# A top-2-of-8 expert layer: token rows through a DRAM table with indirect DMAs, and inner steps of 1024 columns

**Trace summary.** The page is one execution under the profiler, slowest core; times in us unless marked ns, Lnnn a source line. Parts: engine busy times, 40 slices in busy tenths (PEclk is TensorE's granted clock), DMA queues, the critical chain, the costliest instruction groups (busy, mean ns, idle before and its releaser), DMA issues.

```text
span 1601.5 us, 22240 instructions
## 1 busy us (share of the span) xinstructions
PE 1535.1 (96%) x8142; PEld 1311.9 (82%) x8143; DVE 1211.8 (76%) x1029; ACT 1000.8 (62%) x839; POOL 22.6 (1%) x30
## 2 busy tenths in 40 slices
PE   6999989999899979999999999999999999999995
PEld 6898789999787768888888888888888888887884
DVE  4579764544633578888889889889888888888886
ACT  3565533433355347777777777777777777776773
POOL 2000100000000000000000000000000000000000
PEclk9999999999999989999999999999999999999998
DMA  9533365564533239999999999999998998998991
GB/s 329 164 130 119 118 204 205 183 204 163 184 132 106 79 124 357 377 342 340 374 342 338 380 349 338 372 367 321 371 372 312 372 372 319 374 371 298 369 370 50
DMA packets 196386, 440.10 MB, mean 275 GB/s; under 512 B 7007, under 2 KB 29599, under 8 KB 196352
## 3 DMA queue, kind: packets, MB, share of 16 engines
q1 hardware_dynamic: 193904, 431.39, 75.2%
q0 software_dynamic: 2448, 8.23, 1.8%
HBM read 438.48 MB, written 1.11 MB: 274 GB/s over the span
## 4 chain that ended last, share of the span: by engine, by line
PE 81%; DVE 9%; issue 5%; ACT 3%; DMA 1%; DVEq 0%; ACTq 0%; SPq 0%
PE ps L1304 79%; DVE w_lo L779 3%; PE ps L1739 1%; ACT w_hi L496 1%; DVE arena L1235 1%; DMA raw<-in_even_w_in_dram 1%; ACT t_hi L719 1%; DVE stat L848 1%; DVE xn L856 1%; PE ps L1396 0%; DVE xn L863 0%; DVE xn L876 0%; ACT L719 0%; DVE t_lo L785 0%; DVE aT_lo L1098 0%
## 5 line engine op out<-in xcount | busy, mean ns | idle before, releaser
L779 DVE TENSOR_TENSOR w_lo<-raw,w_hi 128x2048 fp32r<-128x2048 f32 x408 | 925.4, 2288 | 191.3 <-ACT w_hi L496 191.3
L496 ACT ACTIVATE w_hi<-raw 128x2048 fp32r<-128x2048 f32 x408 | 781.1, 1917 | 213.1 <-PE ps L1304 207.5
L1304 PE MATMUL ps<-w_hi,t_hi 128*128 128x512 f32 x1096 | 436.1, 398 | 8.4 <-ACT arena L512 2.9
L1304 PE MATMUL ps<-w_hi,t_lo 128*128 128x512 f32 x1096 | 428.6, 391 | 0.0
L1304 PE MATMUL ps<-w_lo,t_hi 128*128 128x512 f32 x1096 | 428.0, 390 | 0.0
L1304 PEld LDWEIGHTS ps<-w_hi,t_hi 128*128 128x128 f32 x1096 | 206.8, 189 | 53.2 <-issue 5.1
L1304 PEld LDWEIGHTS ps<-w_hi,t_lo 128*128 128x128 f32 x1096 | 206.6, 188 | 44.4
L1304 PEld LDWEIGHTS ps<-w_lo,t_hi 128*128 128x128 f32 x1096 | 207.1, 189 | 40.5
L1304 PE MATMUL ps<-t_hi,w_hi 128*128 128x256 f32 x672 | 193.9, 289 | 6.6 <-DVE w_lo L986 3.1
L1304 PE MATMUL ps<-w_hi,aT_hi 128*128 128x512 f32 x496 | 193.8, 391 | 0.0
L1304 PE MATMUL ps<-w_hi,aT_lo 128*128 128x512 f32 x496 | 193.2, 389 | 0.0
(11 more groups left out here) (210 smaller groups left out, 964.8 us busy)
## 6 DMA issues: line engine op xcount, KB each, us to landing
raw<-in_moe_w_in_dram SPq DMA_DIRECT2D x224, 1024.0 KB, 7.1
raw<-in_moe_w_down_dram SPq DMA_DIRECT2D x112, 1024.0 KB, 7.3
raw<-in_ffn_w_in_dram SPq DMA_DIRECT2D x22, 1024.0 KB, 5.4
raw<-in_even_w_in_dram SPq DMA_DIRECT2D x17, 1024.0 KB, 10.8
raw<-in_odd_w_qkv_dram SPq DMA_DIRECT2D x12, 1024.0 KB, 5.1
raw<-in_ffn_w_down_dram SPq DMA_DIRECT2D x11, 1024.0 KB, 4.9
raw<-in_even_w_out_dram SPq DMA_DIRECT2D x6, 1024.0 KB, 5.1
raw<-in_odd_w_out_dram SPq DMA_DIRECT2D x4, 1024.0 KB, 4.8
```

What stands on the lines that cost most here:

```text
L496: act.activation(w_hi[:, n % CUT, :], raw[:, n % RAW, :], ACT.Copy).then_inc(hi_done, 1)
L779: dve.tensor_tensor(w_lo[:, n % CUT, :], raw[:, n % RAW, :], w_hi[:, n % CUT, :].bitcast(F32), ALU.subtract).then_inc(lo_done, 1)
L1304: return pe.matmul(o, a, b, start=start, stop=True, skip_group_check=True)
```

**Timings so far.**

- median of 3 runs: 1603.1 us (1603.04 to 1605.42)
- profiled execution, its time and its span: 1603.26 us, 1601.5 us
- PE, DVE, ACT busy over the span: 96%, 76%, 62%
- 800 to 1000 us (experts): PE busy, granted clock, DMA share and rate: 198.96 us, 1.00, 0.96, 349 GB/s
- first and last matmul of the expert loop: 583.3 us, 1582.7 us
- first addition of the last layer norm: 1588.08 us
- parameters first used by the first layer norm: 214.73 us
- 200 to 260 us: DMA rate; packets of the GpSimd queue: 221 GB/s; 1.72 MB
- 189 to 199 us: moved by the GpSimd queue, and its share of the DMA engines: 2.21 MB, 73%; the weights queue moves nothing
- 853 to 948 us: share of the weights queue: 99.5%
- a 1 MB load in the experts, issue to landing: 7.1 us (in), 7.3 us (down)
- a 512 KB load of `gb`, issue to landing: 3.9 us

**Reference program.**

```python
def moe_swiglu(x, w_router, w_in, w_down):      # w_in (8, 1024, 2 * 3584), w_down (8, 3584, 1024)
    logits = (x @ w_router).astype(jnp.float32)
    top_val, top_idx = lax.top_k(logits, MOE_TOPK)
    gates = jax.nn.softmax(top_val, axis=-1)
    combine = jnp.sum(jax.nn.one_hot(top_idx, N_EXPERTS, dtype=jnp.float32) * gates[..., None], axis=-2)
    def per_row(args):
        xr, cr = args
        g, u = jnp.split(jnp.einsum('sd,edf->sef', xr, w_in), 2, axis=-1)
        act = jax.nn.silu(g) * u * cr.astype(xr.dtype)[..., None]
        return jnp.einsum('sef,efd->sd', act, w_down)
    return lax.map(per_row, (x, combine))
# afterwards: x = layer_norm(DEEPNORM_ALPHA * x + f, ln_ffn_g[l], ln_ffn_b[l])
```

**Patch.** The input rows of both experts of each token are written to a DRAM table of 17 blocks of 128 rows by four indirect DMAs, and each run loads its block (`x_slot`) and transposes it with eight transposes. A run stores its unscaled outputs to its own block, and after the last run four indirect DMAs bring each token its two rows, which are scaled and added in the last layer norm. The table is cleared by one DMA earlier on, on the queue that loads `gb`, directly ahead of those loads. An expert has three steps of 1024 inner columns and one of 512; units of gate and up weights have rows of 4 KB in place of 2 KB; a turn stands one step later, between the gate and the up products of the next step, except for the last one. The number of units and of their products stays.

```diff
-FE_STEPS = FE // 512
+STEPS = [1024, 1024, 1024, 512]
+STEP_AT = [sum(STEPS[:n]) for n in range(len(STEPS))]
 ROUNDS = SEQ // P
+RUNS = NE * ROUNDS
...
+        y_tok = area(0, 2 * TT * D).rearrange("p (k t c) -> p k t c", k=2, t=TT)
+        x_slot = area(4096, D)
+        y_slot = area(5120, D)
+        a_w = area(7168, 1024)
+        s_w = area(8192, 1024)
+        Pm = area(6144, TT * P).rearrange("p (t j) -> p t j", t=TT)
...
+        slots = nc.dram_tensor("rows_by_slot", [(RUNS + 1) * P, D], F32, kind="Internal").ap()
...
+            def up_block(e, c, n):
+                k = UNIT // STEPS[n]
+                for u in range(KC // k):
+                    load(e_in[:, bass.ds(e, 1), k * u:k * u + k, c + STEP_AT[n]:c + STEP_AT[n] + STEPS[n]]
+                         .rearrange("p e k n -> p (e k) n"), k)
+
+            def down_block(e, n):
+                for u in range(STEPS[n] // 256):
+                    k = STEP_AT[n] // P + 2 * u
+                    load(e_dn[:, bass.ds(e, 1), k:k + 2, :].rearrange("p e k n -> p (e k) n"), 2)
+
+            def all_experts(done_runs):
                 with rounds(sp, NE, {unit: 42}) as e:
-                    up_block(e, 0)
-                    up_block(e, FE)
-                    with rounds(sp, FE_STEPS - 1, {unit: 6}) as f:
-                        up_block(e, f * 512 + 512)
-                        up_block(e, f * 512 + 512 + FE)
-                        down_block(e, f * 4)
-                    down_block(e, 4 * (FE_STEPS - 1))
-
-            all_experts()
-
-            sp.wait_ge(rt_dve, 5)
-            with sp.If(sp.value_load(runs[0:1, 0:1], min_val=NE, max_val=NE * ROUNDS) > NE):
-                all_experts()
+                    run = e + done_runs
+                    up_block(e, 0, 0)
+                    up_block(e, FE, 0)
+                    up_block(e, 0, 1)
+                    up_block(e, FE, 1)
+                    down_block(e, 0)
+
+                    sp.wait_ge(sent, 16 * 2 * TT)
+                    y_rows = slots[bass.ds(run * P, P), :]
+                    sp.wait_ge(y_sb, run * 2 + 2)
+                    sp.dma_start(y_rows, y_slot).then_inc(y_out, 16)
+
+                    x_rows = slots[bass.ds(run * P + P, P), :]
+                    sp.wait_ge(ga_ps, run * 2 + 2)
+                    sp.dma_start(x_slot, x_rows).then_inc(slot_in, 16)
+                    up_block(e, 0, 2)
+                    up_block(e, FE, 2)
+                    down_block(e, 1)
+                    up_block(e, 0, 3)
+                    up_block(e, FE, 3)
+                    down_block(e, 2)
+                    down_block(e, 3)
+
+            def last_outputs(n):
+
+                sp.wait_ge(y_sb, 2 * n + 2)
+                sp.dma_start(slots[n * P:n * P + P, :], y_slot).then_inc(y_last, 16)
+
+            all_experts(0)
+
+            sp.wait_ge(rt_dve, 4)
+            with sp.If(sp.value_load(runs[0:1, 0:1], min_val=NE, max_val=RUNS) > NE):
+                all_experts(NE)
+                last_outputs(RUNS)
+            with sp.Else():
+                last_outputs(NE)
...
+            pool.wait_ge(set_up, 5)
+            pool.dma_start(slots.rearrange("(r p) c -> p r c", p=P),
+                           qz_o[:, 0:4, :].rearrange("p h s -> p (h s)").rearrange("p (r c) -> p r c", r=1).to_broadcast([P, RUNS + 1, D])).then_inc(cleared, 16)
...
+            pool.wait_ge(cleared, 16)
+            pool.wait_ge(rows_sb, 2)
+            for k in range(2):
+                for t in range(TT):
+                    n = TT * k + t
+                    pool.indirect_dma_start(slots, bass.IndirectOffsetOnAxis(rows[:, 0, n:n + 1], 0), xn[:, t, :], None).then_inc(sent, 16)
+            pool.wait_ge(y_last, 16)
+            for t in range(TT):
+                for k in range(2):
+                    n = TT * k + t
+                    pool.indirect_dma_start(y_tok[:, k, t, :], None, slots, bass.IndirectOffsetOnAxis(rows[:, 1, n:n + 1], 0)).then_inc(y_back[t], 16)
...
+            def outputs(ahead):
 
                 act.wait_ge(w_used, unit.at(ahead))
                 for b in range(2):
-                    act.activation(y_hi[:, 512 * b:512 * b + 512], ps[:, 4 + b, :], ACT.Copy, scale=cj[:, 0:1]).then_inc(yh, 1)
-
-            def silu():
+                    act.activation(y_slot[:, 512 * b:512 * b + 512], ps[:, 4 + b, :], ACT.Copy).then_inc(y_sb, 1)
+
+            def silu(n):
+                banks = STEPS[n] // 512
                 act.wait_ge(w_used, unit.at(2))
                 act.wait_ge(a_dve, a_c.at())
                 a_c.up()
-                act.activation(s_sb, ps[:, 0, :], ACT.Silu).then_inc(s_act, 1)
+                act.activation(s_w[:, 0:STEPS[n]].rearrange("p (b s) -> p b s", b=banks), ps[:, 0:banks, :], ACT.Silu).then_inc(s_act, 1)
+
+            def turned(n):
+                banks = STEPS[n] // 512
+                act.wait_ge(aT_ps, t_c.up())
+                act.activation(gT_hi[:, 0:STEPS[n]].rearrange("p (b s) -> p b s", b=banks), ps[:, 6:6 + banks, :], ACT.Copy).then_inc(aT_h, 1)
+
+            def cuts(count):
+                for _ in range(count):
+                    hi()
 
             def expert(last=False):
-                out_parts()
-                hi()
-                hi()
-                silu()
-                hi()
-                hi()
-                act_turned()
-                with rounds(act, FE_STEPS - 1, {unit: 6, a_c: 1, t_c: 1}):
-                    hi()
-                    hi()
-                    silu()
-                    for _ in range(4):
-                        hi()
-                    act_turned()
+                cuts(2)
+                outputs(4)
+                cuts(2)
+                silu(0)
+                cuts(8)
+                turned(0)
+                silu(1)
+                cuts(12)
+                turned(1)
+                silu(2)
+                cuts(10)
+                turned(2)
+                silu(3)
+                cuts(2)
+                act.wait_ge(w_used, unit.at(2))
                 gathered()
+                cuts(4)
+                turned(3)
                 if not last:
-                    hi()
-                    hi()
-
-            act.wait_ge(zeroed, 2)
+                    cuts(2)
...
-            dve.memset(cj[:, :], 0.0).then_inc(zeroed, 1)
-            dve.memset(PmT.bitcast(F32), 0.0).then_inc(zeroed, 1)
-            mine(dve.memset(acc, 0.0))
...
+            for k in range(2):
+                mine(dve.tensor_tensor(L(8 + k), L(2 + k), L(1), ALU.mult))
+            settle()
+            for k in range(2):
+                mine(dve.tensor_reduce(rank[:, k, :], L(8 + k), AX_X, ALU.max))
+            settle()
+            for k in range(2):
+                mine(dve.tensor_scalar(rank[:, 2 + k, :], rank[:, k, :], 1000.0 + P, float((NE - 1) * P), ALU.is_ge, ALU.mult))
+                mine(dve.scalar_tensor_tensor(out=rank[:, k, :], in0=l1[:, 2 + k, :], scalar=float(P), in1=rank[:, k, :], op0=ALU.mult, op1=ALU.add))
+            settle()
+            mine(dve.tensor_tensor(rank[:, 0:2, :], rank[:, 0:2, :], rank[:, 2:4, :], ALU.add))
+            settle()
+            for n in range(2):
+                dve.tensor_scalar(rows[:, n, :].rearrange("p (k t) -> p k t", k=2), rank[:, 0:2, :], P * n - 1000.0, None, ALU.add).then_inc(rows_sb, 1)
...
             gathered()
 
             def expert(last=False):
-                out_parts()
-                lo()
-                lo()
-                add_back()
+                cuts(8)
+                gate(0)
+                cuts(4)
+                turned(0)
+                cuts(4)
+                gate(1)
+                cuts(8)
+                turned(1)
                 if last:
 
-                    dve.wait_ge(sc_add, sc_c.at())
+                    dve.wait_ge(sent, 16 * 2 * TT)
                     for t in range(TT):
-                        mine(dve.scalar_tensor_tensor(out=acc[:, t, :], in0=xn[:, t, :], scalar=ALPHA, in1=acc[:, t, :],
-                                                      op0=ALU.mult, op1=ALU.add))
-                lo()
-                gate(1)
-                lo()
-                act_lo(ps[:, 2, :])
-                dve.wait_ge(pmT_ps, mt_c.up())
-                dve.tensor_copy(PmT, ps[:, 3, 0:SEQ]).then_inc(pmT_sb, 1)
-                dve.tensor_copy(cj[:, :], ps[:, 3, SEQ:SEQ + 1]).then_inc(pmT_sb, 1)
-                turn_round()
-                select()
-                with rounds(dve, FE_STEPS - 1, {unit: 6, s_c: 1, t_c: 1}):
-                    for _ in range(4):
-                        lo()
-                    gate(2)
-                    lo()
-                    lo()
-                    act_lo(ps[:, 2, :])
+                        mine(dve.tensor_scalar(xn[:, t, :], xn[:, t, :], ALPHA, None, ALU.mult))
+                cuts(4)
+                gate(2)
+                cuts(6)
+                turned(2)
+                cuts(2)
+                gate(3)
```

(228 more changed lines are left out.)

12 lines of the change are left out of this document (removed).

**After the run.** Change in run time: +2.6%.

The changed kernel takes 1645.3 us (median of 4 runs, 1642.61 to 1646.35) against 1603.4 us: the ratio is 1.0256, with a 95% interval of 1.0238 to 1.0274. It is slower by 42 us, 19 us above the top of the predicted range.

The account below looks back on a forecast made before the run. The prediction took the expert loop to be bound by TensorE. It summed 1603 - 17 (loop) + 20 (clearing) + 9 (end) - 2 (memsets) = 1613, less what 4 KB rows may ease: 1610 us, range 1582 to 1626 us.

Parts of the forecast that it names:

- The loop is bound by TensorE, and what leaves TensorE is worth 46 us: Expert loop: without gather, scatter products and small transposes, with eight new transposes, about 119 us an expert, 46 less in all.
- Pauses of 4 us an expert give back 22 to 32 us: Expert loop: stalls after two wide turns (1.1 us each) and the last turn (1.7), leaving 24 to 14 us; 17 taken.
- The clearing costs 20 us: Ahead of the first norm's parameters: clearing 8.9 MB takes 24 us at 370 GB/s, about 20 reaching the chain.
- The end costs 9 us more: After the last product: store, indirect loads of 3.9 us each and two operations for one add about 9 us to 5.4.
- Three memsets less save 2 us: Outside the expert loop: three memsets fewer were to save 2 us.
- Rows of 4 KB may ease 3 us: Weight loads: rows of 4 KB might ease the time from the summed 1613 us to the stated 1610.
- The strongest way to the other side, 1575 us: Clearing hides behind the projection and its weights, three cut buffers absorb stalls: about 1575 us; faster by over 0.2%: 0.32.

Follow-up runs that it names:

- all three edits: Changed kernel with the clearing behind the norm and router loads, last turn half a down block earlier, Silu two cuts later: 1567.2 us, ratio 0.9773.

**Why the prediction was wrong.**

The main cause of the measured outcome is the clearing of the table. It stood directly ahead of the first norm's parameters on one DMA queue, and the norm waited 26.9 us for them; with the clearing issued behind those loads, and nothing else changed, the kernel took 1617.8 us in place of 1645.3. The rest, about 15 us, is a longer end (+10.0 us) and an expert loop that lost its whole gain to pauses of TensorE and to its lower clock behind some of them (+4.9 us).

- *The loop is bound by TensorE, and what leaves TensorE is worth 46 us.* Right about the bound, and nearly right in size. The terms (a gather of 3.5 us, eight scatter products of 1.8, small transposes of about 1, less 0.9 for the new transposes) add up to 5.4 us an expert, 43 us in all and not 46. With the pauses taken away and the clearing moved, an expert took 119.13 us against 124.50 in the kernel before (1094.40 to 1218.90 us, from one turn of `Pm` to the next), 5.4 us less. The loop took 953.1 us against 999.0, 45.9 less, since the last expert of the kernel before has a pause of 2.02 us with seven products at the lower clock behind it.
- *Pauses of 4 us an expert give back 22 to 32 us; with 29 of them taken, the loop gains 17.* This is the step that failed. The loop became 4.9 us longer, so 51 us came back, 6.4 us an expert. A wide turn is one of 1024 columns, whose copy and Silu stand ahead of ScalarE's next cut: the two pauses behind such turns were forecast at 1.1 us each and were 0.69 us. The pause at the last turn of an expert was forecast at 1.7 us and was 1.96; the times that the forecast cites (808.72 less 806.8 us) give 1.9. Three terms were missing. First, a pause of 1.16 us at the first Silu of each expert: a table load of 1.28 us stands ahead of it. It was in the trace of the kernel before as well, where the Silu was half as wide and TensorE waited at most 0.2 us for `w_lo` anywhere in the loop. Second, in six of the eight experts about eight products ran at 0.425 us in place of 0.227 us after the pause at the last turn, 1.6 us each time: an expert with them takes 126.05 us (1232.64 to 1358.69), one without 124.46 us (1108.18 to 1232.64). Third, each restart costs about 0.1 us (0.33 us for the first product). The pauses, these products and the restarts add up to about 6.1 us an expert. With the last turn moved into the down products the kernel took 32.7 us less, with Silu two cuts later 22.2 us less.
- *The clearing costs 20 us.* The mechanism was right, the size too small: 26.9 us in the trace, 27.6 us when undone. The estimate took 24 us of transfer and let 4 us hide. But the parameters landed 36.7 us after issue, because a 2 MB load ahead of the clearing (of `F_o`, attention biases, issued at 191.59 us and 10.7 us to landing) and the weights beside it shared the engines: from 198 to 232 us the queue of the clearing had 77.5% and that of the weights 25.1% of them. And the parameters were wanted from 206.4 us on and not from 214.7. Both queues moved data at once, and on GpSimd's queue the parameters waited behind the clearing: it landed at 232.2 us, they at 232.7 and 235.1 us. Two 1 MB weight loads beside it landed in 18.5 and 28.4 us, where the medians of their kinds are 4.8 and 5.3 us, late but in time.
- *The end costs 9 us more.* Right in size: 10.0 us. Its parts were off. An indirect load took 5.25 us and not 3.9, and the time from the last product to the first addition was 4.0 us in the kernel before (1582.7 to 1586.73) and not 5.4.
- *Three memsets less save 2 us.* Not seen: with the clearing moved the loop began at 584.10 us, 0.8 us later than before. The changed kernel's own trace can't show it, since that execution was already 1.8 us behind at 45 us, which the one with the clearing moved was not.
- *Rows of 4 KB may ease 3 us.* No gain seen: a load landed 0.1 us sooner, and TensorE waited for none in either kernel.
- *The strongest way to the other side, 1575 us,* needed the clearing to hide and the pauses to be absorbed. Neither happened by itself. When both were arranged for, the kernel took 1567.2 us.

The table load is 1.28 us in each place where the traces show one. On the clock, the granted share was 0.50 from 858 to 860 us and 1.00 from 1108 to 1112 us, with 0.425 and 0.227 us from start to start for 512 columns.

**What to carry to other kernels.**

The 8.9 MB clearing, which nothing needed soon, held up the three small loads issued behind it on its queue: they landed 34.8 to 36.7 us after issue, and 7.4 to 8.8 us after it when they were issued ahead of the clearing. Put such a transfer behind the loads that somebody waits for, and look at what lands next and not at the bandwidth. Where one engine must feed another in program order, a wider operation puts off the next feed: from 512 to 1024 columns the Silu and the copy of a turn each went from 0.60 to 1.03 us on ScalarE, and TensorE, which had waited at most 0.2 us for `w_lo`, waited 0.69 and 1.16 us. For each such place compare the spare time of the narrow version with the added time, table loads included. Give the last turn of a loop body products to hide behind, as a pause of 2 us on TensorE cost 2.2 us here by itself and 3.8 us where slow products came behind it. An expert without that pause took 121.8 us, against 124.46 and 126.05.

**What the runs showed of the hardware.**

- In the expert loop TensorE's granted clock fell to half after a pause of 1.96 us and not in it: the granted share was 1.00 from 855.00 to 856.50 us and 0.50 from 857.50 to 860.50 us. The first slow product began 1.3 us after TensorE had resumed (857.34 after 856.04 us), and from 0 to 1.5 us after in the other five cases of the kernel after; at 1232.64 us it was the first product itself. These products lasted 3.4 to 3.5 us in the kernel after (857.34 to 860.71, 1232.64 to 1236.16 us). Pauses of 0.69 and 1.16 us in the loop had no such effect. Six of eight pauses of about 2 us had it, four of eight with the clearing moved, five of eight with Silu later, and the one of 2.02 us in the kernel before. Ahead of the loop a shorter pause had it: in the kernel after, the share was 1.00 in a pause of 1.45 us (up to 570.50 us) and 0.50 from 571 to 577.15 us, another pause of 1.08 us included. TensorE counts as fully busy while the products are slow, 4.00 us of 4.00 from 857 to 861 us.
- The clearing, whose source is 4 KB on each partition written to 17 blocks, ran the DMA engines at 415 GB/s on average together with the weights beside it (DMA view, 205 to 232 us), above the 379 GB/s of the weights alone in the kernel with all three edits (600 to 1500 us).
- Weights in rows of 4 KB landed in 7.0 us in place of 7.1 us for rows of 2 KB. That difference reached no wait, as TensorE waited for no DMA in the loop either way. 379 GB/s was sustained over 900 us when it ran without pauses.
